# gg, ry and mo as thin weights-stationary fp32 matmuls behind the wide matmuls of the v jobs

**Trace summary.** One profiled execution on the slowest core, in us unless ns is written; L12 is line 12 of the kernel. 1 busy time (PEld: TensorE's weight loads), 2 busy tenths in 40 slices (PEclk: granted clock), 3 DMA queues, 4 the chain that ended last, 5 costly groups with the idle time before them and its releaser, 6 DMA issues.

```text
span 365.9 us, 5004 instructions; the slowest of 8 cores (363.1 to 365.9 us)
## 1 busy us (share of the span) xinstructions
PE 348.0 (95%) x1774; PEld 234.0 (64%) x1774; DVE 244.4 (67%) x469; ACT 217.5 (59%) x350; POOL 143.2 (39%) x87
## 2 busy tenths in 40 slices
PE   8799999999999999999999999997899999999991
PEld 8799786689999997675464433343455555445550
DVE  1898278744468735898934892747367787769971
ACT  3944762505445426537668911458689898886951
POOL 1076400372222123454150000519686878687000
PEclk9999899999999999969999999999999999999997
DMA  7987500621221129685788999999999999999910
GB/s 198 317 309 251 168 1 2 168 64 57 75 99 60 57 64 348 215 251 196 232 261 245 241 306 324 342 340 314 287 323 351 301 342 299 334 335 349 317 68 30
DMA packets 22801, 80.86 MB, mean 221 GB/s; under 512 B 2862, under 2 KB 3134, under 8 KB 22706
## 3 DMA queue, kind: packets, MB, share of 16 engines
q1 hardware_dynamic: 22072, 77.40, 66.2%
q0 software_dynamic: 704, 3.14, 2.8%
HBM read 79.35 MB, written 1.19 MB: 220 GB/s over the span
## 4 chain that ended last, share of the span: by engine, by line
PE 81%; DVE 6%; ACT 5%; POOL 2%; DMA 2%; issue 1%; SPq 0%; DVEq 0%; ACTq 0%
PE ps L534 66%; POOL wlo L456 2%; DVE wlo L456 2%; ACT whi L905 2%; PE ps L787 2%; PE ps L548 2%; DMA raw<-w 2%; PE ps L754 1%; PE ps L684 1%; PE ps L738 1%; PE ps L740 1%; PE ps L562 1%; ACT xnh L915 1%; DVE acc L1460 1%; DVE mrow L1266 1%
## 5 line engine op out<-in xcount | busy, mean ns | idle before, releaser
L456 POOL TENSOR_TENSOR wlo<-raw,whi 128x1024 fp32r<-128x1024 f32 x52 | 127.6, 2469 | 139.9 <-ACT whi L905 139.9
L905 ACT ACTIVATE whi<-raw 128x1024 fp32r<-128x1024 f32 x100 | 102.1, 1052 | 23.4 <-DMA raw<-w 16.1
L456 DVE TENSOR_TENSOR wlo<-raw,whi 128x1024 fp32r<-128x1024 f32 x48 | 79.2, 1676 | 17.0 <-ACT whi L905 16.1
L534 PE MATMUL ps<-xnh,whi 128*128 128x258 f32 x176 | 37.2, 293 | 3.1 <-DVE wlo L456 1.7
L534 PE MATMUL ps<-xnh,wlo 128*128 128x258 f32 x176 | 35.5, 283 | 0.0
L534 PE MATMUL ps<-xnl,whi 128*128 128x258 f32 x176 | 35.4, 283 | 0.0
L534 PE MATMUL ps<-whi,xn2h 128*70 128x512 f32 x66 | 30.4, 460 | 3.3 <-POOL wlo L456 1.7
L534 PEld LDWEIGHTS ps<-xnh,whi 128*128 128x128 f32 x176 | 27.5, 189 | 4.5 <-issue 2.1
L534 PE MATMUL ps<-raw,xno 128*70 128x512 f32 x64 | 28.0, 593 | 0.0
L534 PEld LDWEIGHTS ps<-xnh,wlo 128*128 128x128 f32 x176 | 27.4, 190 | 0.0
L534 PEld LDWEIGHTS ps<-xnl,whi 128*128 128x128 f32 x176 | 27.3, 189 | 0.0
(11 more groups left out here) (338 smaller groups left out, 646.0 us busy)
## 6 DMA issues: line engine op xcount, KB each, us to landing
raw<-w SPq DMA_DIRECT2D x139, 512.0 KB, 14.2
xr<-x SPq DMA_DIRECT2D x4, 516.0 KB, 9.2
gates<-bgate POOLq DMA_DIRECT2D x1, 840.0 KB, 8.7
wm<-wm POOLq DMA_DIRECT2D x1, 768.0 KB, 6.0
o_C<-cno SPq DMA_DIRECT2D x1, 516.0 KB
bd<-bd POOLq DMA_DIRECT2D x1, 512.0 KB, 6.3
con<-con SPq DMA_DIRECT2D x1, 455.5 KB, 13.2
xo<-xo POOLq DMA_DIRECT2D x1, 280.0 KB, 8.1
```

The lines of the kernel that those rows point to most:

```text
L456: eng.tensor_tensor(wlo[SLOT[u]], raw[SLOT[u]], whi[:, PLACE[u] % HS].bitcast(F32), ALU.subtract)\
L534: ins = mm(*args, **flags)
L905: func(whi[:, j % HS], raw[SLOT[u]], ACT.Copy).then_inc(s("hi"), 1)
```

**Starting point.**

| | before |
|---|---|
| time, median of 3 runs | 368.94 us (368.37 to 369.89) |
| profiled execution, its own time | 367.66 us |
| span of its slowest core | 365.9 us |
| TensorE matmuls busy | 348.0 us (95%) |
| VectorE busy | 244.4 us (67%) |
| ScalarE busy | 217.5 us (59%) |
| GpSimd busy | 143.2 us (39%) |
| mean DMA rate over the span | 221 GB/s |
| turn transposes (gg, ry, mo) in the chain of waits | 0.25, 0.25, 0.30 us |
| matmuls of one RG-LRU gate step (wide, 4-column) | 1.72 + 0.34 us |

**Computes.**

```python
xn = rmsnorm(x, p['norm_mix_g'])
proj = (xn @ p['w_in'] + p['b_in']).astype(f32)
gq, gk, gv, gg, ga, mu, mi, mf, mo, rx, ry, gates = jnp.split(proj, _offsets(IN_SIZES), axis=-1)
...
o_gla = head_rmsnorm(o.reshape(B, L, GLA_V), p['gla_norm_g'], GLA_HEADS) * jax.nn.silu(gg)
...
o_m = head_rmsnorm(hm.reshape(B, L, M_WIDTH), p['mlstm_norm_g'], M_HEADS) * jax.nn.sigmoid(mo)
...
r_g = jax.nn.sigmoid(blockdiag(xc, p['w_rglru_r']) + p['b_rglru_r'].astype(f32))
i_g = jax.nn.sigmoid(blockdiag(xc, p['w_rglru_i']) + p['b_rglru_i'].astype(f32))
hr, rh_new = rglru(xc, r_g, i_g, p['rglru_lambda'], rh.astype(f32))
o_r = hr * jax.nn.gelu(ry)
...
g3 = jax.nn.sigmoid(gates).reshape(B, L, N_BRANCH, D_MODEL)
mix = (g3[:, :, 0] * (o_gla @ wb[:GLA_V]) + g3[:, :, 1] * (o_m @ wb[GLA_V:GLA_V + M_WIDTH])
       + g3[:, :, 2] * (o_r @ wb[GLA_V + M_WIDTH:]))
x = (x.astype(f32) + mix @ p['w_out'].astype(f32)).astype(dt)
```

**Change tried.** gg, ry and mo leave the list of jobs that take turns on the banks. Each becomes four thin units of eight 128 x 128 tiles; with the weights stationary and the 70 own token columns moving, in plain fp32, their result has features on the partitions and needs no transpose. Their 96 matmuls stand one behind each wide matmul of v jobs 1 to 4. VectorE scales and biases them (two operations for each of the three) in v2, v3 and v4. Gate jobs 0 to 3 are split in place of 1 and 2. The mixers' steps move to other jobs.

```diff
-        [("mu", i) for i in range(4)] + [("rx", i) for i in range(4)] + [("gg", 0), ("ry", 0), ("mo", 0)] + \
-        [("gate", i) for i in range(6)]
+        [("mu", i) for i in range(4)] + [("rx", i) for i in range(4)] + [("gate", i) for i in range(6)]
...
+THIN = [(name, j) for name in TURNED for j in range(4)]
+THIN_JOB = 1
+THIN_BANK = (1, 3, 1)
...
-GATES_SPLIT = (1, 2)
+GATES_SPLIT = (0, 1, 2, 3)
...
-    "mu3": [("mconv", 3), ("gstate", 0)], "rx1": [("mown", 0)], "rx2": [("mtok", 0), ("mtok", 1)],
-    "rx3": [("mtok", 2), ("mtok", 3)], "gg0": [("rgc", 0), ("rgc", 1), ("mC", 0)],
-    "ry0": [("rgc", 2), ("turn", 0), ("mnum", 0), ("rgc", 3)], "mo0": [("mnorm", 0), ("rgg", 0)],
-    "gate0": [("turn", 1), ("rgg", 1)], "gate1": [("rgg", 2), ("turn", 2)],
-    "gate2": [("acts", 0), ("gfin", 0), ("gfin", 1), ("rgg", 3), ("rgx", 0)],
-    "gate3": [("mst", 0), ("rgh", 0), ("sigm", 0), ("sigm", 1)], "gate4": [("rgs", 0), ("gfin", 2)],
+    "mu3": [("mconv", 3), ("gstate", 0), ("acts", 0), ("acts", 1)], "rx0": [("gfin", 0)], "rx1": [("mown", 0)],
+    "rx2": [("mtok", 0), ("mtok", 1)], "rx3": [("mtok", 2), ("mtok", 3)],
+    "gate0": [("rgc", 0), ("rgc", 1), ("mC", 0)], "gate1": [("rgc", 2), ("mnum", 0), ("rgc", 3), ("rgg", 0)],
+    "gate2": [("mnorm", 0), ("rgg", 1), ("acts", 2), ("rgg", 2)], "gate3": [("gfin", 1), ("rgg", 3), ("rgx", 0)],
+    "gate4": [("mst", 0), ("rgh", 0), ("sigm", 0), ("sigm", 1)], "gate5": [("rgs", 0), ("gfin", 2)],
...
+            def thin_matmul(n):
+
+                t, k = divmod(n, KD)
+                w, j = divmod(t, 4)
+                u = THIN0 + t
...
+                ins = mm(bank(THIN_BANK[w])[:, j * OWN:(j + 1) * OWN], raw[SLOT[u]][:, k, :], xno[:, k, :],
+                         start=k == 0, stop=k == KD - 1)
+                if k == KD - 1:
+                    ins.then_inc(s("thin"), 1)
...
-                        w = weights(b + 4 * k, 4, shows=i == (0 if 4 * k < UB else NG))
-                        ins = moving(big[0:m, :], (xnh[:, k, a:a + m], xnl[:, k, a:a + m]), w, k == 0, k == KD - 1)
+                        wh, wl = weights(b + 4 * k, 4, shows=i == (0 if 4 * k < UB else NG))
+                        for q, (x, w) in enumerate(((xnh, wh), (xnh, wl), (xnl, wh))):
+                            ins = wmm(big[0:m, :], x[:, k, a:a + m], w, start=k == 0 and q == 0, stop=k == KD - 1 and q == 2)
+                            if i >= THIN_JOB:
+                                thin_matmul(3 * KD * (i - THIN_JOB) + 3 * k + q)
...
+            def thin(w):
+                dve.wait_ge(s("thin"), 4 * (w + 1))
+                own_w = pj[:, 4 * w:4 * w + 4, :]
+                then(v.tensor_tensor(own_w, heads(bank(THIN_BANK[w]), OWN), over(rv[:, own], 4), ALU.mult))
+                v.tensor_tensor(own_w, own_w, spread(par_("b" + TURNED[w], 0, 4), OWN), ALU.add).then_inc(s("pj"), 1)
```

More of the change, by code:

```diff
@@ L99 @@
 FRONT = [("small", 0), ("k", 0), ("k", 1), ("q", 0)] + [("v", g) for g in range(NG + 1)] + \
-        [("mu", i) for i in range(4)] + [("rx", i) for i in range(4)] + [("gg", 0), ("ry", 0), ("mo", 0)] + \
-        [("gate", i) for i in range(6)]
+        [("mu", i) for i in range(4)] + [("rx", i) for i in range(4)] + [("gate", i) for i in range(6)]
 TAIL = [("br", q) for q in range(6)] + [("out", h) for h in range(2)] + [("up", c) for c in range(NC)] + \
        [("down", h) for h in range(2)]
-JOBS = FRONT + TAIL
-WHOLE = ("small", "k", "mu", "rx")
-SIZE = {"small": KD, "k": KD, "mu": KD, "rx": KD, "q": 2 * KD, "gg": 4 * KD, "ry": 4 * KD, "mo": 4 * KD, "gate": 4 * KD,
+TURNS = FRONT + TAIL
+SIZE = {"small": KD, "k": KD, "mu": KD, "rx": KD, "q": 2 * KD, "gg": KD, "ry": KD, "mo": KD, "gate": 4 * KD,
         "br": 4 * CW4, "out": CW4 * KD, "up": CW4 * KD, "down": CW4 * NF}
+THIN = [(name, j) for name in TURNED for j in range(4)]
+THIN_JOB = 1
+THIN_BANK = (1, 3, 1)
+WHOLE = ("small", "k", "mu", "rx") + TURNED
+_n = FRONT.index(("mu", 0))
+JOBS = FRONT[:_n] + THIN + FRONT[_n:] + TAIL
 UB = 8
@@ L112 @@
 Extra = namedtuple("Extra", "job unit slots opener sem count")
-EXTRA = (Extra(("ry", 0), 2, 4, ("gg", 0), "job", JOBS.index(("rx", 3)) + 1),
-         Extra(("br", 2), 0, 3, ("gate", 4), "cno", 1), Extra(("out", 0), 2, 3, ("br", 0), "o", 3))
+EXTRA = (Extra(("gate", 1), 2, 4, ("gate", 0), "job", TURNS.index(("rx", 3)) + 1),
+         Extra(("br", 3), 0, 3, ("gate", 5), "cno", 1), Extra(("out", 0), 2, 3, ("br", 0), "o", 3))
 OPENS = [None] * SLOTS + [e for e in EXTRA for _ in range(e.slots)]
@@ L117 @@
 DOWN_FIRST = 5
+V0, V_LAST = TURNS.index(("v", 0)), TURNS.index(("v", NG))
 UNIT0, OWNER = {}, []
-for _n, (_what, _i) in enumerate(JOBS):
+for _what, _i in JOBS:
     if _what == "v" and _i < NG:
@@ L122 @@
     UNIT0[_what, _i] = len(OWNER)
-    OWNER += [_n - NG] + [_n] * (4 * KD // UB - 1) if _what == "v" else [_n] * (SIZE[_what] // UB)
+    if _what in TURNED:
+        OWNER.append(V0 + THIN_JOB + THIN.index((_what, _i)) // 3)
+    else:
+        _n = TURNS.index((_what, _i))
+        OWNER += [V0] + [_n] * (4 * KD // UB - 1) if _what == "v" else [_n] * (SIZE[_what] // UB)
 for _i in range(NG):
@@ L127, with freed, after, freed_at @@
 N_BLOCKS = UB * UNITS
-GATES_SPLIT = (1, 2)
+THIN0 = UNIT0[THIN[0]]
+THINS = range(THIN0, THIN0 + len(THIN))
+def freed(u):
+    if u in THINS:
+        return "thin", u - THIN0 + 1
+    return "unit_read", u + 1 - (len(THIN) if u > THIN0 else 0)
+def after(u):
+    return u + 1 if u + 1 not in THINS else THIN0 + len(THIN)
+def freed_at(u):
+    return THIN0 + 9 + (u - UNIT0["v", 0]) * 0.75 if UNIT0["v", 0] <= u < THIN0 else u
+GATES_SPLIT = (0, 1, 2, 3)
 KS = 6
 PLAIN = {UNIT0["gate", _i] + _b for _i in range(6) if _i not in GATES_SPLIT for _b in range(CW4 * KD // UB)} | \
-        set(range(UNIT0["br", 0], UNIT0["out", 0])) | \
+        set(range(UNIT0["br", 0], UNIT0["out", 0])) | set(THINS) | \
         {UNIT0["up", _c] + _b for _c in range(NC) for _b in range(CW4 * KS // UB, CW4 * KD // UB)}
@@ L143 @@
             _last.update({_k: -1 for _k in range(len(_last), len(_last) + _e.slots)})
-    _k = min(_last, key=_last.get)
+    _k = min(_last, key=lambda _s: freed_at(_last[_s]))
     BEFORE.append(_last[_k] if _last[_k] >= 0 else None)
@@ L152 @@
         _free = BEFORE[_u] + 2
+        if UNIT0["v", 0] <= BEFORE[_u] < THIN0 <= _u:
+            _free = THIN0 + len(THIN) + BEFORE[_u] // (THIN0 - 1)
     else:
@@ L160, in rounded_at @@
 def rounded_at(n):
-    return [u for j, u in enumerate(SPLIT) if (OWNER[max(SPLIT[j - HS] + 1, COMES[u])] if j >= HS else -1) == n]
+    return [u for j, u in enumerate(SPLIT) if (OWNER[max(after(SPLIT[j - HS]), COMES[u])] if j >= HS else -1) == n]
 def lo_engine(u):
-    what = JOBS[OWNER[u]][0]
+    what = TURNS[OWNER[u]][0]
     if u < 3:
@@ L172, in lo_engine @@
         return ("dve", "pool")[u % 2]
-    if what in ("gate", "out") + TURNED:
+    if what in ("gate", "out"):
         return ("pool", "dve")[u % 2]
     if what == "up":
-        k = u - UNIT0[JOBS[OWNER[u]]]
+        k = u - UNIT0[TURNS[OWNER[u]]]
         return "dve" if k == 2 and u > UNIT0["up", 1] or k == 1 and u < UNIT0["up", 2] else "pool"
     return "dve" if what == "down" and u - UNIT0["down", 0] not in (0, 1, 3, 4, 6) else "pool"
-K_TWO = JOBS.index(("k", 1))
+K_TWO = TURNS.index(("k", 1))
 LO_COUNT = {}
@@ L188 @@
 STEPS = {
-    "small0": [("ms", 0)], "k1": [("rcol", 0)], "q0": [("a2", 0)], "v0": [("qturn", 0), ("glog", 0), ("gexp", 0)], "v2": [("gkt", 0), ("mrows", 0)], "v4": [("mrowt", 0)],
+    "small0": [("ms", 0)], "k1": [("rcol", 0)], "q0": [("a2", 0)], "v0": [("qturn", 0), ("glog", 0), ("gexp", 0)],
+    "v2": [("thin", 0), ("gkt", 0), ("mrows", 0)], "v3": [("thin", 1)], "v4": [("thin", 2), ("mrowt", 0)],
     "mu0": [("gS", 0), ("lam", 0), ("mconv", 0)], "mu1": [("go", 0), ("mconv", 1)], "mu2": [("xown", 0), ("mconv", 2), ("gnorm", 0)],
-    "mu3": [("mconv", 3), ("gstate", 0)], "rx1": [("mown", 0)], "rx2": [("mtok", 0), ("mtok", 1)],
-    "rx3": [("mtok", 2), ("mtok", 3)], "gg0": [("rgc", 0), ("rgc", 1), ("mC", 0)],
-    "ry0": [("rgc", 2), ("turn", 0), ("mnum", 0), ("rgc", 3)], "mo0": [("mnorm", 0), ("rgg", 0)],
-    "gate0": [("turn", 1), ("rgg", 1)], "gate1": [("rgg", 2), ("turn", 2)],
-    "gate2": [("acts", 0), ("gfin", 0), ("gfin", 1), ("rgg", 3), ("rgx", 0)],
-    "gate3": [("mst", 0), ("rgh", 0), ("sigm", 0), ("sigm", 1)], "gate4": [("rgs", 0), ("gfin", 2)],
+    "mu3": [("mconv", 3), ("gstate", 0), ("acts", 0), ("acts", 1)], "rx0": [("gfin", 0)], "rx1": [("mown", 0)],
[3 more added lines that the diff above has]
+    "gate4": [("mst", 0), ("rgh", 0), ("sigm", 0), ("sigm", 1)], "gate5": [("rgs", 0), ("gfin", 2)],
 }
@@ L331, in layer @@
         tq = at("tq", [OWN, 2, N4])
+        rv = at("rv", [P, T], tq_at + 4 * N4)
+        top[0] = up32(tq_at + 4 * (N4 + T))
         pj = at("pj", [P, NJ, OWN])
-        rv = at("rv", [P, T], tq_at + 4 * N4)
         orr = at("orr", [P, 4, OWN], mrs_at)
@@ L399, in branch_bank @@
```

(61 more changed lines are left out.)

**Outcome.** Change in run time: +6.5%.

The changed kernel takes 392.84 us (median of 10 runs, 391.54 to 395.35), the kernel before beside it 368.63 us (368.05 to 369.89): a ratio of 1.0655, 95% interval 1.063 to 1.0681. The spans of the two profiled cores differ as much: 389.7 against 365.9 us, +23.8. In some executions, whatever the kernel, two to six cores have a granted clock near 0.9 and take some per cent longer; the times given here leave these (disturbed) executions out, which leaves one of ten for the kernel of the first experiment and one of two for that of the last.

The account below looks back on a forecast made before the run. TensorE was taken to set the time, its matmuls forming a chain without a gap. Work off, work on and a new wait summed to -21.2 + 19 + 2.6 = +0.4 us, giving 369.4 us, range 365.0 to 374.0.

Parts of the forecast that it names:

- What leaves the path: TensorE's chain: gg, ry and mo 18 us, their transposes 0.8, two gate jobs now split 2.4; together 21.2 us off.
- The thin matmuls: On TensorE, 96 fp32 matmuls bounded by their weight load, 0.18 to 0.21 us each; at 0.2, 19 us put on.
- the new waits: Waits the new order brings to TensorE; one counted, between two RG-LRU gate steps behind gate job 2, 2.6 us.
- The clock: Job mo (7.48 us) holds a lower-clock stretch that may come back elsewhere, so the three jobs count as 18 us.
- The wait that was counted: Behind gate job 2, TensorE waits for ScalarE's 4.7 us of work, 2.1 of it covered by matmuls: about 2.6 us.
- The danger named: VectorE, busy from 150 to 187 us, brings split weights late to gate jobs 2 and 3: 4 us more, 373.4 us.
- the earlier arrival of the weights: Weights move to a time when the DMA engines are nearly idle, but they bounded nothing: no time gained.

Follow-up runs that it names:

- the first experiment: The changed kernel with VectorE taking the results of gate jobs 0 and 1 after the convolution rgc 2: 381.25 us (one time).
- the last: The kernel of the first experiment with 84 of the 96 thin matmuls left out, loads and waits kept: 367.12 us (one time).

**Why the prediction was wrong.**

The forecast was 369.4 us, within 365 to 374; the kernel took 392.84, 24.2 more than the kernel before. The main cause is a wait that the forecast did not have: VectorE, which works in a fixed order, stood 14.1 us for the gates' bias, and TensorE behind it 11.74 us. With the two operations that need the bias put later the kernel took 381.25 us; the kernel before with nothing but this wait added took 382.84 in place of 368.67 (one execution each).

- **What leaves the path: right.** The forecast took off three jobs of 5.72, 5.72 and 7.48 us (counted as 18), their transposes, and 1.2 us for each of two gate jobs that are split, 21.2 us together. All of this left TensorE's work, and the split gate jobs ran in 5.6 to 5.7 us, as counted.
- **The thin matmuls: the sum right, in part by luck.** The forecast put 19 us on for 96 of them, at one price of 0.18 to 0.21 us each. Behind wide matmuls with 128 stationary columns they cost 0.22 us, behind those with 62 or 70 columns 0.17, 18.7 us in all. Both prices lie outside that range; that the price depends on the wide matmul was not foreseen, and half of each kind brings the mean back to 0.2. So the exchange alone was nearly even, and by these figures the gain could at best have been about 2 us.
- **The step that failed: the new waits.** Only one was counted, 2.6 us for ScalarE behind gate job 2. The one that mattered was not seen. The changed order makes gate job 0 the first job after rx, and VectorE's next operation is then to add the gates' bias to its result. That bias can only be issued after the matmuls of the step mC, since it lands in the memory of their operands, kw and vm; it was issued at 174.15 us and took 9 us to land. VectorE stood 14.1 us for it. The convolutions and the operand qn of TensorE's next step, mnum, which need no bias, stood behind it, and so TensorE stood 11.74 us (10.8 to 12.5 on the eight cores). This wait is about half of the 24 us, and with the lower clock in the two steps behind it about 15. Put later, it gave back 11.6 us, as 2.7 us of waiting and the lower clock remained; added to the kernel before, it cost 14.2.
- **The clock: put at nothing beyond 0.9 us.** Behind the wait mnum ran at a granted clock of 0.50 and took 7.3 in place of 5.2 us, and the two RG-LRU gate steps that ran mostly at the lower level took 3.4 and 4.0 in place of 2.06 us; 5.4 us. The Trainium skill, "TensorE: Matmul & The Clock Gate", What's actually happening, says that "the default state is throttled, and activity releases the throttle"; the trace agrees in that TensorE was idle when the clock fell, at about 185 us, and that the clock was 1.00 again from 202 us on, after 11 us of work. But a wait is not needed for a fall: in the kernel before the clock went to 0.50 in the middle of mnum, with no wait of more than 0.2 us around it.
- **The wait that was counted: right, a size off.** The forecast had TensorE stand 2.6 us between two RG-LRU gate steps, for ScalarE's two table loads, a root and four sigmoids. It stood 4.43 us, since ScalarE rounded four units of weights first and began the first table load 1.8 us after the first step's matmuls had begun. With the root and its two table loads put behind the sigmoids it stood 1.3 us, and the mean span of a core fell by 4.4 us.
- **The sum of the stretch.** By the forecast the stretch from gg to the last gate job should have gone from 80.0 to 61.4 us; it took 79.2. The 17.8 us between are, to 0.2 us, 11.7 for the bias, 1.8 for the larger wait behind gate job 2 and 5.4 for the clock, less 0.9 that had been kept back for it. The other stages missed the forecast by less: mu and rx took 3.3 us more, the stretch ahead of the v jobs 0.9 and that from the branches to the end 1.3, where it had nothing.
- **The danger named was not what happened.** A VectorE with too much to do in a shorter stretch was said to cost some 4 us. It stood idle instead. With the bias out of the way 2.7 us of waiting for qn were left: there VectorE's operation on 16 columns took 2.33 us (from 179.10 us), beside a subtraction of GpSimd that ran from 179.05 to 181.39 us, and 0.17 us in the changed kernel. That GpSimd's work is the reason was not tried.
- **What stays.** With both waits shortened the kernel took 377.83 us, still 9.2 over the one before. By stages, from its trace: v jobs +18.4, mu and rx +3.3, branches to the end +1.9, the start +1.0, the gates -14.7. The forecast put the earlier arrival of the weights at nothing, but the first job of mu now waits 0.65 us for its weights, which pass through the ring behind the thin ones, and takes 7.39 in place of 5.97 us at a clock of 0.79. The rest of the 3.3 us lies in waits for VectorE and ScalarE in mu 3 and rx, where Silu and Gelu now stand with a table load of 1.28 us. How these share it was not tried.

**What to carry to other kernels.**

When jobs are taken out of a list, look at what they stood in front of: the bias had 30 us between its issue and its first use only because ry, mo and other work lay between; without them VectorE stood 14.1 us. For every engine that works in order, ask what its first operation in the new place waits for, and what stands behind it that doesn't need it; a job's own matmuls may be early, and taking its result out of the bank can still block everything. And price thin matmuls with stationary weights by a row of the same shape: 128 x 128 fp32 against 70 columns cost 0.17 to 0.22 us even behind a wide one, so moving 12 units of weights this way took as long as streaming them.

**What the runs showed of the hardware.**

- A thin matmul costs less behind a wide one with few stationary columns: 0.17 us with 62 or 70 of them, 0.22 with 128. That would fit the next wide matmul's weight load being part of the price; it was not tried.
- The clock fell behind short waits, and without one. In the kernel before, TensorE waited no more than 0.2 us around mnum, a step of small matmuls (4 to 280 columns); the granted clock was 1.00 from 156.4 to 158 us, 0.78 to 160 and 0.50 to 166. With 2.7 us of waiting ahead of it mnum took about 7.3 us on most cores and 5.3 to 5.5 on three. With 84 thin matmuls left out, the first job of mu stood behind a wait of 1.8 us and ran at a mean of 0.68:

```profile
77.20:85.50 8.30, 8.29 (x49) 8.30 (x50) 1.06 (x8) 2.93 (x3) 8.30 (x5) 0.68 0.57 194
```

- The bias, 840 KB written to 70 partitions, took 7.6 to 11.9 us from issue to landing over the cores of the six kernels (9.0 on the profiled core of the changed kernel), in a stretch in which the weights were loading as well.
